# Every second weight block of a one-layer decoder kernel issued by GpSimd instead of SyncE

## The chip, the cores and the metric

The program runs on all 8 cores of one Trainium2 chip. Each core works on 64 of the 512 tokens and reads its own copy of all the weights. The metric is the device time in microseconds (us) of the slowest core; a run is one execution of the program on the eight cores.

## What is computed

One layer of a decoder trunk in float32, on 512 tokens of width 2048. Cut to what matters:

```
n = rms_norm(h, g_mix);  z = n @ w_in            # 2048 x 8704: q | k | v | conv B, C, h | two gates
y_attn = sliding_window_attention(q, k, v, sinks) @ w_attn_o
y_conv = (B * conv3(C * h)) @ w_conv_o
h = h + (sigmoid(ga) * y_attn + sigmoid(gc) * y_conv) @ w_out
h = h + cross_attention(rms_norm(h, g_xattn), rms_norm(mem, g_mem), w_xq, w_xkv, w_xo)   # 256 memory tokens
gu = rms_norm(h, g_ffn) @ w_gate_up              # 2048 x 11264
h = h + (silu(g) * u) @ w_down                   # 5632 x 2048
return rms_norm(h, g_final)
```

Every weight is used once on each core, with 64 rows of tokens as the stationary operand of the matmul and the weight as the moving one. So the whole of the weights, 248 slots of 1 MiB, passes once through each core.

## The kernel before, in words

**The ring.** The host packs all weights into 248 slots of 128 partitions x 2048 float32 (`SLOT`), in the order in which TensorE uses them, two slots to a block (`PER` = 2), 124 blocks in all. A block lies contiguously in memory (16 KiB for each partition), with some 81 KiB of padding behind it. In the core's own memory there is a ring of 16 slots (`RING`), that is 8 blocks. Stages by slot: q 8, kv 4, conv C and h 16, conv B 8, the two gates 16 + 16, memory keys and values 8, conv output 8, attention output 8, merged output 16, cross query 4, cross output 4, gate and up 88, down 44.

**Who loads.** SyncE (SP, L339 to L366) issues every weight load, in block order: it waits until both slots of the block that lay there before are used (`s_used`, L345), then issues one DMA of 2 MiB that signals the block's `s_loaded` (L355). The last block but one (slots 244 and 245) goes in two DMAs of 1 MiB (L347, L348), and the last (slots 246 and 247) in one of 1 MiB and three pieces of 512, 256 and 256 KiB with signals of their own (L351, L353), so that TensorE can start on what has landed. SP also loads the core's own rows of x ahead of all (L341), the 128 rows before them behind the first block (L358), and the memory rows behind block 8, for which it first waits until TensorE has transposed the halo rows (L361, L363). At the end it stores one half of the output (L365). ScalarE issues the constants and parameters (L754, L755) at the start, a small gain vector later, and the other half of the output (L913). GpSimd has no part in the program's work.

**Who uses.** TensorE (L369 on) goes through the slots in order. Before the first matmul of a slot it waits for `loaded(n)`, and its last matmul of the slot signals `s_used` (`narrow` L413, `wide` L388, and in the down projection L701 to L741). In the memory stage (L564 to L597) ScalarE and VectorE first split each weight into a high and a low part (L854, L1062) and VectorE frees the slots (L1068). Behind the last down slot come a short sum of squares (L746), a few small VectorE and ScalarE operations (L904 to L911, L1139 to L1149) and the two stores.

**Order.** Nothing but the ring sets the order: a block is issued when the block eight places earlier has been used.

Of the kernel before, what the change touches and what calls it, by code (L numbers as in the profile page):

```python
# [65 lines left out]
SLOT = 2048  # L66
RING = 16
PER = 2
# [16 lines left out]
SLOTS = S_DOWN + FT  # L85
# [5 lines left out]
LAST_PIECES = ((0, SLOT // 2), (SLOT // 2, SLOT // 4 * 3), (SLOT // 4 * 3, SLOT))  # L91
# [20 lines left out]
def build_program():  # L112
# [13 lines left out]
    def stored(n):  # L126
        return weights_d[n // PER:n // PER + 1, 0:P * PER * SLOT].rearrange("a (p w) -> (a p) w", p=P)
    out_d = nc.dram_tensor("out_folded", [P, D // 2], F32, kind="ExternalOutput").ap()

    with ExitStack() as ctx:  # L130
# [9 lines left out]
        def put(name, shape):  # L140

            offset = used_bytes[0]
            used_bytes[0] += -(-int(np.prod(shape[1:])) * 4 // 32) * 32
            return at(name, offset, shape)
# [5 lines left out]
        def sem(name):  # L150
            return ctx.enter_context(nc.semaphore(name))


        ring = put("ring", [P, RING, SLOT])
# [80 lines left out]
        s_loaded = [sem(f"slots_loaded{i}") for i in range(RING // PER)]  # L235
# [75 lines left out]
        s_last = [sem(f"last_slots_piece{i}_loaded") for i in range(len(LAST_PIECES))]  # L311
# [17 lines left out]
        def used(n):  # L329

            return s_used[n % RING], n // RING + 1

        def slot(n):
            return ring[:, n % RING, :]

        block = ctx.enter_context(nc.Block())


        @block.sync  # L339
        def _(sp):  # L340
            sp.dma_start(h[:, :], x_own_d).then_inc(s_x, 16)  # L341
            for n in range(0, SLOTS, PER):
                if n >= RING:
                    for i in range(PER):
                        sp.wait_ge(*used(n + i - RING))  # L345
                if n == SLOTS - 2 * PER:
                    sp.dma_start(slot(n), stored(n)[:, 0:SLOT]).then_inc(s_loaded[n % RING // PER], 16)  # L347
                    sp.dma_start(slot(n + 1), stored(n)[:, SLOT:2 * SLOT]).then_inc(s_late, 16)  # L348
                    continue
                if n == SLOTS - PER:  # L350
                    sp.dma_start(slot(n), stored(n)[:, 0:SLOT]).then_inc(s_loaded[n % RING // PER], 16)  # L351
                    for (lo, hi), signal in zip(LAST_PIECES, s_last):
                        sp.dma_start(slot(n + 1)[:, lo:hi], stored(n)[:, SLOT + lo:SLOT + hi]).then_inc(signal, 16)  # L353
                    continue
                sp.dma_start(ring[:, n % RING:n % RING + PER, :].rearrange("p a w -> p (a w)"), stored(n)  # L355
                             ).then_inc(s_loaded[n % RING // PER], 16)
                if n == 0:
                    sp.dma_start(x_halo[:, :], x_halo_d).then_inc(s_halo, 16)  # L358
                if n == RING:

                    sp.wait_ge(s_haloT, 4)  # L361
                    for mt in range(MT):
                        sp.dma_start(mem_rows[mt][:, :], mem_d[mt]).then_inc(s_mem[mt], 16)  # L363
            sp.wait_ge(s_y1, 2)
            sp.dma_start(out_d[:, BANK:2 * BANK], y[:, BANK:2 * BANK]).then_inc(s_out[1], 16)  # L365
            sp.wait_ge(s_out[1], 16)  # L366


        @block.tensor  # L369
# [892 lines left out]
```

## Time and profile before

| what | value |
|---|---|
| median of 3 runs | 791.97 us (791.08 to 792.28) |
| the profiled execution's own time | 792.59 us |
| its span on the slowest core (core 4), first to last instruction | 791.1 us |
| spans of the 8 cores | 785.6 to 791.1 us |
| TensorE busy | 613.0 us (77% of the span) |
| read from memory | 263.99 MB |

The span lies inside the execution's own time, with 1.5 us around it. The profiled execution is 0.6 us (0.08%) above the median of the runs. "Busy" counts an engine's instructions, not its waits; the DMA engines are the 16 that move data for the core, whichever engine issued the transfer, and their queues are named by the issuer (q1 is SP's, q10 is ScalarE's). The time from issue to landing of a DMA holds the time that it stands in its queue.

### The profile page before, as it was taken

Reading aid. Unit: us, or ns where it says so; the run is one execution under the profiler, and the core shown is the slowest. Engines: PE = TensorE matmul, PEld = TensorE weight load, DVE = VectorE, ACT = ScalarE, POOL = GpSimd, SP = SyncE. Lnnn points to the kernel's source line nnn. Section 1 sums busy time; section 2 is a strip of 40 time slices with the busy share of each in tenths; the row PEclk is TensorE's granted clock in tenths of the full one; section 3 lists DMA queues with packets and bytes.
Section 4 is the critical chain, followed back from the end, with each engine's and each line's share of the span. In section 5 each row is a group of like instructions: output and inputs, shape, how many; then the busy total and the mean of one; then the engine's idle time right before and its main releaser. Section 6 shows DMA issues by size and latency. Waiting matters only on the chain.

```text
span 791.1 us, 7161 instructions; the slowest of 8 cores (785.6 to 791.1 us)
## 1 busy us (share of the span) xinstructions
PE 613.0 (77%) x2842; PEld 266.9 (34%) x2842; DVE 88.0 (11%) x195; ACT 71.0 (9%) x137; POOL 0.2 (0%) x4
## 2 busy tenths in 40 slices
PE   3899997758779999996798776666657678776656
PEld 1343232213227853524332222222222253223445
DVE  1203000302006641002010000000000001000000
ACT  2003010202004310201220000000000000000000
POOL 0000000000000000000000000000000000000000
PEclk9999989998898898989698899999998888989997
DMA  9999999999999999999999999999999999999993
GB/s 278 334 343 341 339 341 341 339 337 336 336 345 339 343 341 342 341 345 341 345 338 345 342 352 342 344 342 345 339 350 341 340 347 338 347 348 339 345 342 125
DMA packets 19619, 264.96 MB, mean 335 GB/s; under 512 B 2306, under 2 KB 2434, under 8 KB 3204
## 3 DMA queue, kind: packets, MB, share of 16 engines
q1 hardware_dynamic: 19152, 263.99, 97.5%
q10 hardware_dynamic: 436, 0.53, 0.2%
q8 instruction: 23, 0.38, 0.2%
q14 instruction: 8, 0.07, 0.0%
HBM read 263.99 MB, written 0.52 MB: 334 GB/s over the span
## 4 chain that ended last, share of the span: by engine, by line
DMA 69%; PE 28%; issue 1%; ACT 1%; DVE 1%; SPq 0%; DVEq 0%; ACTq 0%
DMA ring<-weights 69%; PE bank L587 6%; PE bank L394 6%; PE bank L419 4%; PE bank L726 2%; PE bank L471 2%; PE bank L457 2%; PE bank L406 2%; PE bank L477 1%; PE bank L452 1%; PE bank L570 0%; PE bank L664 0%; SPq L355 0%; PE bank L553 0%; PE bank L746 0%
## 5 line engine op out<-in xcount | busy, mean ns | idle before, releaser
L419 PE MATMUL bank<-ring,x_t 128*64 128x512 f32 (+1 forms) x960 | 227.3, 626 | 91.2 <-DMA ring<-weights 83.3
L419 PEld LDWEIGHTS bank<-ring,x_t 128*64 128x64 f32 x960 | 84.3, 155 | 225.9 <-issue 221.7
L726 PE MATMUL bank<-ring,hid_t 128*64 128x256 f32 (+1 forms) x528 | 90.4, 494 | 35.6 <-DMA ring<-weights 34.9
L394 PE MATMUL bank<-ring,x_t 128*64 128x512 f32 x256 | 67.9, 680 | 27.1 <-DMA ring<-weights 26.8
L726 PEld LDWEIGHTS bank<-ring,hid_t 128*64 128x64 f32 x528 | 45.9, 148 | 79.4 <-issue 72.1
L394 PEld LDWEIGHTS bank<-ring,x_t 128*64 128x64 f32 x256 | 22.7, 154 | 70.7 <-issue 70.7
L471 PE MATMUL bank<-ring,x_t 128*64 128x512 f32 x128 | 32.5, 655 | 0.0
L587 PE MATMUL bank<-w_hi,mem_hi 128*128 128x512 f32 x64 | 28.2, 441 | 1.7 <-DVE w_lo L1062 1.7
L394 PE MATMUL bank<-ring,merged_t 128*64 128x512 f32 x112 | 27.3, 650 | 0.4 <-ACT merged_t L758 0.4
L587 PE MATMUL bank<-w_hi,mem_lo 128*128 128x512 f32 x64 | 26.7, 417 | 0.0
L587 PE MATMUL bank<-w_lo,mem_hi 128*128 128x512 f32 x64 | 26.7, 417 | 0.0
L898 ACT ACTIVATE silu<-bank,stats 128x512 f32<-128x512 f32 (+1 forms) x6 | 3.9, 652 | 222.8 <-PE bank L419 222.8
L758 ACT ACTIVATE w_hi<-ring 128x512 fp32r<-128x512 f32 x32 | 19.9, 632 | 28.0 <-PE bank L587 28.0
L1062 DVE TENSOR_TENSOR w_lo<-ring,w_hi 128x512 fp32r<-128x512 f32 x32 | 20.5, 682 | 0.0
L1123 DVE SCALAR_TENSOR_TENSOR hid<-bank,stats,silu 128x512 f32<-128x512 f32 (+1 forms) x6 | 4.2, 705 | 131.1 <-PE bank L419 131.1
L1114 DVE COPY hid_t<-bank 128x512 f32<-128x512 f32 (+1 forms) x6 | 3.9, 646 | 121.4 <-PE bank L679 121.4
L477 PE MATMUL bank<-ring,halo_t 128*32 128x512 f32 x128 | 17.2, 661 | 0.0
L471 PEld LDWEIGHTS bank<-ring,x_t 128*64 128x64 f32 x128 | 9.1, 146 | 23.2 <-issue 23.2
L394 PE MATMUL bank<-ring,conv_t 128*64 128x512 f32 x64 | 16.3, 673 | 0.0
L457 PE MATMUL bank<-ring,halo_t 128*128 128x512 f32 x32 | 14.8, 605 | 0.0
L587 PEld LDWEIGHTS bank<-w_hi,mem_hi 128*128 128x128 f32 x64 | 13.1, 205 | 5.0 <-issue 2.9
L394 PEld LDWEIGHTS bank<-ring,merged_t 128*64 128x64 f32 x112 | 8.8, 147 | 17.5 <-issue 17.5
(186 smaller groups left out, 278.5 us busy)
## 6 DMA issues: line engine op xcount, KB each, us to landing
ring<-weights SPq DMA_DIRECT2D x122, 2048.0 KB, 44.0
ring<-weights SPq DMA_DIRECT2D x3, 1024.0 KB, 42.8
mem_rows<-mem_rows SPq DMA_DIRECT2D x2, 1024.0 KB, 43.0
x_halo<-x_halo SPq DMA_DIRECT2D x1, 1024.0 KB, 15.3
h<-x_own SPq DMA_DIRECT2D x1, 512.0 KB, 4.7
ring<-weights SPq DMA_DIRECT2D x1, 512.0 KB, 40.6
ring<-weights SPq DMA_DIRECT2D x2, 256.0 KB, 37.7
out_folded<-y ACTq DMA_DIRECT2D x1, 256.0 KB, 3.1
```

Source lines behind the costliest of these rows:

```text
L394: mm = nc.tensor.matmul(banks[c][half * T:half * T + T, :], left, slot(n)[:, col:col + BANK], start=first, stop=last)
L406: mm = nc.tensor.matmul(banks[c][half * T:half * T + T, :], left(k), slot(n + k)[:, col:col + BANK], start=k == first, stop=k == last)
L419: mm = nc.tensor.matmul(bk[half * T:half * T + T, 0:width], left(k), slot(n)[:, col:col + width], start=k == 0, stop=k == KT - 1)
L452: nc.tensor.matmul(bank[1][part * T:part * T + T, 0:NKV * HD], row(k), slot(n)[:, BANK * i + 256 * part:BANK * i + 256 * part + 256], star ...
L457: mm = nc.tensor.matmul(bank[6][:, :], halo_t[:, k, :], slot(n)[:, BANK * i:BANK * i + BANK], start=k == 0, stop=k == KT - 1)
L471: nc.tensor.matmul(bk[half * T:half * T + T, :], row(k), slot(m)[:, col:col + BANK], start=k == 0, stop=k == KT - 1)
L477: mm = nc.tensor.matmul(bank[3][32 * part:32 * part + 32, :], halo_t[:, k, HALO - 32:HALO], slot(m)[:, col:col + BANK], start=k == 0, stop ...
L587: mm = nc.tensor.matmul(xkv_bank[c][mt][:, :], rows, w[:, j % SPLITS, :], start=k == 0 and i == 0, stop=k == KT - 1 and i == 2)
L726: mm = nc.tensor.matmul(bank[bk][half * T:half * T + T, 0:width], hid_t[:, k, :], slot(n)[:, col:col + width], start=k == 0, stop=k == FT - 1)
L758: return nc.scalar.activation(out, src, ACT.Copy, scale=scale)
L1062: low = nc.vector.tensor_tensor(w_lo[:, j % SPLITS, :], slot(S_MEM + k // 2)[:, col:col + XW], w_hi[:, j % SPLITS, :], ALU.subtract)
L1123: nc.vector.scalar_tensor_tensor(hid[:, i % 2, 0:w], bank[(7, 6)[i % 2]][:, 0:w], rms[5], silu[:, i % 2, 0:w], ALU.mult, ALU.mult).then_in ...
```

## The change

SP's loop now takes every second block (0, 2, 4, ... 122). A new GpSimd (POOL) stream takes the blocks between (1, 3, ... 123), with the same waits on the same slots, the same sizes and the same signals. The last block with its three pieces is GpSimd's, the last but one stays SP's. All other loads stay where they were. TensorE's order and its waits are not touched. `used`, `slot`, `stored` and `LAST_PIECES` are as before.

```diff
--- before.py
+++ after.py
@@ -339,7 +339,7 @@
         @block.sync
         def _(sp):
             sp.dma_start(h[:, :], x_own_d).then_inc(s_x, 16)
-            for n in range(0, SLOTS, PER):
+            for n in range(0, SLOTS, 2 * PER):
                 if n >= RING:
                     for i in range(PER):
                         sp.wait_ge(*used(n + i - RING))
@@ -347,11 +347,6 @@
                     sp.dma_start(slot(n), stored(n)[:, 0:SLOT]).then_inc(s_loaded[n % RING // PER], 16)
                     sp.dma_start(slot(n + 1), stored(n)[:, SLOT:2 * SLOT]).then_inc(s_late, 16)
                     continue
-                if n == SLOTS - PER:
-                    sp.dma_start(slot(n), stored(n)[:, 0:SLOT]).then_inc(s_loaded[n % RING // PER], 16)
-                    for (lo, hi), signal in zip(LAST_PIECES, s_last):
-                        sp.dma_start(slot(n + 1)[:, lo:hi], stored(n)[:, SLOT + lo:SLOT + hi]).then_inc(signal, 16)
-                    continue
                 sp.dma_start(ring[:, n % RING:n % RING + PER, :].rearrange("p a w -> p (a w)"), stored(n)
                              ).then_inc(s_loaded[n % RING // PER], 16)
                 if n == 0:
@@ -364,6 +359,22 @@
             sp.wait_ge(s_y1, 2)
             sp.dma_start(out_d[:, BANK:2 * BANK], y[:, BANK:2 * BANK]).then_inc(s_out[1], 16)
             sp.wait_ge(s_out[1], 16)
+
+
+        @block.gpsimd
+        def _(pool):
+
+            for n in range(PER, SLOTS, 2 * PER):
+                if n >= RING:
+                    for i in range(PER):
+                        pool.wait_ge(*used(n + i - RING))
+                if n == SLOTS - PER:
+                    pool.dma_start(slot(n), stored(n)[:, 0:SLOT]).then_inc(s_loaded[n % RING // PER], 16)
+                    for (lo, hi), signal in zip(LAST_PIECES, s_last):
+                        pool.dma_start(slot(n + 1)[:, lo:hi], stored(n)[:, SLOT + lo:SLOT + hi]).then_inc(signal, 16)
+                    continue
+                pool.dma_start(ring[:, n % RING:n % RING + PER, :].rearrange("p a w -> p (a w)"), stored(n)
+                             ).then_inc(s_loaded[n % RING // PER], 16)
 
 
         @block.tensor
```

## Rows read from the trace of the kernel before

**Rows 1.** Page, parts 2 and 3: the span in 40 slices, and the DMA queues.

```profile
DMA  9999999999999999999999999999999999999993
GB/s 278 334 343 341 339 341 341 339 337 336 336 345 339 343 341 342 341 345 341 345 338 345 342 352 342 344 342 345 339 350 341 340 347 338 347 348 339 345 342 125
...
q1 hardware_dynamic: 19152, 263.99, 97.5%
q10 hardware_dynamic: 436, 0.53, 0.2%
```

**Rows 2.** Windows of 50 us: busy by engine, PE clock, DMA share, GB/s.

```profile
core 4: us, PE busy (x) PEld busy (x) DVE busy (x) ACT busy (x) POOL busy (x), PEclk, DMA share, GB/s
...
50.00:100.00 50.00, 50.00 (x250) 15.55 (x250) 6.76 (x30) 6.54 (x14) 0.00 (x0) 0.94 1.00 341
...
150.00:200.00 50.00, 35.51 (x154) 13.63 (x152) 5.55 (x9) 4.57 (x8) 0.00 (x0) 0.91 1.00 337
...
250.00:300.00 50.00, 50.00 (x217) 33.18 (x217) 26.00 (x48) 14.55 (x23) 0.00 (x0) 0.90 1.00 342
...
450.00:500.00 50.00, 34.73 (x132) 11.84 (x132) 1.44 (x2) 0.69 (x1) 0.00 (x0) 0.90 1.00 345
```

**Rows 3.** Windows view of 20 to 770 us: core 4, and under it core 0.

```profile
20.00:770.00 750.00, 593.16 (x2716) 253.27 (x2716) 84.49 (x184) 65.07 (x128) 0.00 (x0) 0.90 1.00 342
...
core 0: us, PE busy (x) PEld busy (x) DVE busy (x) ACT busy (x) POOL busy (x), PEclk, DMA share, GB/s
20.00:770.00 750.00, 582.91 (x2726) 251.88 (x2726) 84.59 (x184) 65.63 (x130) 0.00 (x0) 0.92 1.00 343
```

**Rows 4.** Waits of SP's queue: waited for, us in total, times, longest us.

```profile
SPq L345 <- PE bank L419: 301.6, 106, 12.6
...
SPq L361 <- PE bank L439: 5.4, 1, 5.4
```

**Rows 5.** Line L355 over the span: its issues, in ns, and issue to landing.

```profile
L355 SPq DMA_DIRECT2D ring<-weights x122: 327/328/728, 1.5 to 726.6; - x122
...
DMA to landing us min/median/max: 12.4/44.0/54.1
```

**Rows 6.** The chain that ended last, its last pieces: start us, us, what.

```profile
726.56 45.34 DMA ring<-weights
771.90 0.14 issue
772.04 12.27 PE bank L726 x96
784.31 1.44 PE bank L746 x12
```

**Rows 7.** Timeline of the start: start us, us, engine, line, operation.

```profile
2.45 20.74 SPq L355 DMA_DIRECT2D ring<-weights  x8
...
14.22 1.29 DVE L940 TENSOR_TENSOR x_t<-bank,params_s 128x512 f32<-128x512 f32 x2 [7.89 <-DMA params_s<-params]
15.73 0.32 PEld L419 LDWEIGHTS bank<-ring,x_t 128*64 128x64 f32 x4 [8.01 <-issue]
```

**Rows 8.** Line L355, issues of the stretch 230 to 290 us alone.

```profile
DMA to landing us min/median/max: 16.2/25.7/44.1
```

**Rows 9.** Line L353, the three pieces of the last slot: issues, in ns.

```profile
L353 SPq DMA_DIRECT2D ring<-weights x3: 1620/4567/5245, 741.0 to 747.3; - x3
```

**Rows 10.** Timeline of the end: two slots of the last stage on TensorE.

```profile
765.34 3.67 PE L726 MATMUL bank<-ring,hid_t 128*64 128x256 f32 x32 [1.83 <-DMA ring<-weights]
```

**Rows 11.** DMA view of 751 to 791 us: GB/s in slices, and the last issue.

```profile
GB/s 360 360 295 377 377 328 344 295 393 377 328 311 319 393 344 303 352 352 303 356 352 322 320 283 285 203 129 72 31 25 27 14 0 0 0 0 0 176 348 0
...
ring<-weights SPq DMA_DIRECT2D x1, 256.0 KB, 35.7
```

**Rows 12.** DMA view of 0 to 60 us: GB/s in 40 slices.

```profile
GB/s 0 91 346 408 224 269 336 280 248 355 311 366 350 339 306 371 317 339 328 360 360 339 306 360 306 339 328 360 339 328 360 333 371 360 339 295 382 339 350 328
```

## The prediction

> **What bounds it now.** I read the page's slices first. The row of the DMA engines' busy share is nine tenths or more in all slices but the last, and their rate stays between 334 and 352 GB/s in every slice but the first and the last; q1, SP's queue, moved 263.99 MB, nearly all of it weights [rows 1]. The windows of 50 us say the same from stage to stage. TensorE is busy for all 50 us in 50 to 100 and in 250 to 300, and for 35 in others, and yet the DMA share is 1.00 and the rate 337 to 345 GB/s in each [rows 2]. So no stage changes the pace: the bytes do. From 20 to 770 us this core moved 342 GB/s, core 0 343, and the other six one of the two [rows 3]. 263.99 MB at 342 GB/s are 771.9 us; one per cent of rate is worth 7.7 us.
>
> The waits of SP's queue show what the issuer does: in its largest group it waits 106 times, 301.6 us, for TensorE to free a slot [rows 4]. That looks like a load stream held up by TensorE, and isn't: a block takes 44.0 us at the median from issue to landing [rows 5], while 2.097 MB at 342 GB/s are 6.1 us. Seven blocks stand in the queue, and a late issue only makes it shorter. The chain of waits, read from its end, confirms it: 45.34 us of DMA, then 12.27 us of TensorE, a short sum, and the few operations and stores [rows 6].
>
> **The change, part by part.** *Issues.* GpSimd takes 62 of 124 blocks: 61 whole ones and the four DMAs of the last. An issue costs SP 0.328 us at the median [rows 5], so 61 x 0.328 = 20.0 us of issuing leaves SP, and the 61 pairs of waits with it. SP spends hundreds of us waiting, the engines never lack a block: worth 0.
>
> *What is behind what.* Before, block n stood behind block n-1 in one queue. Now SP's wait for the halo rows (5.4 us, L361 [rows 4]) holds back its own blocks only; as nothing ran dry behind it, nothing is won. At the start GpSimd's first four blocks compete with x, the halo rows, the constants and the parameters. Today VectorE waits for the parameters until 14.22 us and TensorE's first weight load follows at 15.73 us; the first blocks are issued from 1.5 to 23.2 us [rows 7]. The parameters now share the engines with two queues, not one; an estimate from those rows: a third of the engines in place of half, so half as much time again, some 7 us later. Cover: the seven blocks queued, 44 us. Cost 0; without the cover it would be those 7 us.
>
> *Pairing.* If the engines divide themselves between two full queues, two blocks are under way together and each takes 12.3 us. The earlier of a pair can land up to 6.1 us later than before, TensorE starts it that much later and frees it that much later. This matters only where the queue is short. The shortest is in the memory stage, where TensorE sets the pace: a block issued there lands after 16.2 us at least [rows 8], so without its own 6.1 us there are 10 us of work ahead of it. 10 less 6.1 leaves 4 us: no idle engines, cost 0. This is the thinnest cover; gone, it costs what is missing, once for each of the few blocks of the stage.
>
> *GpSimd's own issue.* No row shows GpSimd issuing a DMA. Nearest is SP's 0.328 us, and in the hold-ups of the last pieces up to 5.2 us [rows 9]; against covers of 10 us in the memory stage and near 40 us elsewhere both ends cost 0.
>
> *The end.* Here order does count. TensorE takes 3.67 us for two slots of the last stage, 1.84 for one [rows 10]. The last piece was issued at 747.3 us [rows 9] and landed 35.7 us later [rows 11], at 783.0; TensorE ended at 784.31 [rows 6], 1.3 us behind it. Now the last block but one comes from SP and the last from GpSimd, side by side. If both end together, slots 245, 246 and 247 are all still to do at the last landing: 3 x 1.84 = 5.5 us, so 5.5 - 1.3 = **4.2 us** more. If SP's runs half a block ahead, it ends when 1 MB of GpSimd's is left, which the engines then move in 3.07 us; TensorE does the three slots from there and ends 5.5 - 3.07 = 2.4 us behind the last landing, **1.1 us** more. If GpSimd's runs ahead, slot 245 is the last to land and the sum is that of the first case; if it runs a full block behind, all is as before, 0. I take 2.7, between the two interleaved cases, because a free slot is given to SP and GpSimd in turn, at different times, but nothing keeps the distance; the ends 0 and 4.2 stay for the range.
>
> *The rate.* Nothing in this trace has two queues with large blocks, so its change is bounded by the rates of this one: windows of 337 and 345 GB/s [rows 2] against 342 make +11.5 us and -6.7 us, the slices of 336 and 352 [rows 1], the first two left out, +13.8 us and -21.9 us. I take 0: eight cores at 342 or 343, through stages of very different TensorE and VectorE work, look like a limit of what lies behind the engines, and the bytes and their piece sizes stay the same.
>
> **Sum.** 792.59 us (the profiled execution; 791.1 of span and 1.5 around it) + 0 + 2.7 = 795.3. That execution lies 0.6 us above the median of the runs, so I forecast **794.7 us**.
>
> **The trace against a rule.** By the rows, two queues could raise the rate or not; a peak of 408 GB/s in a slice of 1.5 us at the start [rows 12] says that the engines can go faster than their 342. The Trainium skill (DMA: Bandwidth & Descriptors, "Issuing engines are not separate DMA queues") says that transfers started by different engines run on the same 16 DMA engines and interleave, and that only the sequencer's issue time is saved. By that the rate term is 0 and no gain is left, since the issue time is covered; by the best slice it would be -21.9 us.
>
> **Rivals.** *Faster: the second queue fills pauses (0.25).* Place: each DMA engine, all through the span. If an engine whose transfer is held up can go on with one from its other queue, the rate rises. For it: those 408 GB/s, and the swing of neighbouring 1 us slices between 295 and 393 late in the span [rows 11], which is what engines look like that are held up now and then, and not at their own limit. Against it: the same 342 to 343 on all cores. Price: between the window of 345 and the slice of 352, -6.7 to -21.9, in the middle -14; with the tail +2.7 **780 us**. It decides from +0.35% of rate on (2.7 of 771.9), which pays for the tail.
>
> *Slower: two streams disturb each other (0.22).* Each engine now alternates between two blocks that lie 2.18 MB apart. For it: the rate moves between 337 and 345 with the same queue and the same sizes, so what is read together seems to matter. Against it: neighbouring blocks overlap in the single queue too. Price: +11.5 to +13.8, say +12, and the tail: **807 us**.
>
> *Slower: GpSimd is late (0.05).* Place: the memory stage, where VectorE is busy 26.0 of 50 us [rows 2] and the cover is 10 us, 4 with pairing. If GpSimd can't prepare a transfer while VectorE works, each of its blocks comes later, and beyond the cover the engines stand idle. If four blocks are each 6 us too late: +24, **819 us**. Against it: it needs hold-ups much longer than any instruction of VectorE. The Trainium skill (SBUF — State Buffer, "SBUF: two separate sides") tells of such a lock: VectorE in a two-port mode keeps GpSimd from writing the descriptors of its transfers. No run here shows it yet.
>
> *The change does not do what it says* would be: one queue is served ahead of the other, so that the blocks don't come in turn. TensorE then waits for the slower queue, the ring holds the faster one back, the bytes still set the pace; this costs the tail of 4.2 us at most and is part of my forecast.
>
> **How the numbers follow.** The forecast (rate within 0.3%, tail 0 to 4.2) has 0.48, and gives 790 to 798. A difference of 0.2%, 1.6 us, is about what a measurement of this kernel can tell from no change, so the bounds are 790.4 and 793.6. Of the forecast's 0.48, 0.03 lies below, 0.17 between and 0.28 above. The faster rival adds 0.25 below, the two slower ones 0.27 above: faster 0.28, same 0.17, slower 0.55. The range runs from 779, the middle of the faster rival, to 809, the slower one with a little more tail; about half of the first, the late GpSimd and the worst of the second are left out, some 0.2. The forecast's own range is 790 to 798.
>
> **What would show it.** Right: two load queues with some 130 MB each, the same 342 GB/s in the windows, DMA share 1.00 throughout, landing times near 44 us for both queues, and a TensorE end 2 to 6 us behind the last landing. The issue term is right if SP's waits shrink and nothing else moves. Wrong, faster: a rate above 343.2 GB/s in the windows from 20 to 770 us on all cores. Wrong, slower: a rate below 341 in them, or slices with the DMA share under nine tenths in the memory stage, where landing times would tell which queue was late.

## The result, and the profile after

The dealt kernel takes **804.77 us** at the median of 10 runs (802.36 to 812.12), the kernel before 792.12 us in 10 runs beside it (790.74 to 794.81). The ratio is 1.0163, with an interval of 1.0137 to 1.0189: 12.7 us slower. The profiled execution took 803.29 us with a span of 801.7 us on core 4, which was also the core that ended last before, with 791.1 us. The 10.6 us between these two spans are what the traces have to explain.

The page of the changed kernel, its slices of the span and its two load queues, answers to [rows 1]:

```profile
DMA  8999999999999978999999999999999999999993
GB/s 262 342 333 326 337 343 343 340 346 341 339 344 346 337 236 263 344 342 347 338 345 350 341 346 345 340 340 341 352 345 342 344 348 345 340 343 335 347 341 143
...
q1 hardware_dynamic: 9792, 133.96, 49.2%
q0 software_dynamic: 9232, 130.03, 47.2%
```

The windows of three stretches, for core 4 (the columns are those of [rows 2]), put a size to it:

```profile
20.00:250.00 230.00, 186.57 (x826) 67.85 (x827) 28.04 (x76) 23.41 (x52) 8.47 (x16) 0.87 1.00 340
250.00:350.00 100.00, 97.88 (x438) 58.56 (x437) 38.65 (x70) 25.93 (x44) 4.24 (x8) 0.91 0.91 304
350.00:770.00 420.00, 303.23 (x1408) 124.65 (x1406) 19.48 (x40) 17.85 (x34) 19.59 (x37) 0.91 1.00 344
```

The rate did not change: 340 and 344 GB/s ahead of and behind one stretch, where the kernel before had 339 and 343 in the same windows of this core (342 from 20 to 770 us [rows 3]). What is new is a hole. In the slices from 280 to 320 us the DMA engines are busy for seven and eight tenths and move 236 and 263 GB/s; in the whole stretch of 250 to 350 us they move 304. That is (342 - 304) x 100 / 342 = 11.1 us of transfer that was not done. The other seven cores move 300 to 333 GB/s in that stretch. It is the memory stage, the place with the thinnest cover, that is, with the least work queued ahead of a block.

A finer DMA view of 240 to 340 us, in 2.5 us slices with the busy share of the DMA engines above and the rate below, shows that the engines have nothing to do, not that they go slower:

```profile
DMA  9999999999999999998389710799999999999999
GB/s 370 334 347 360 334 328 347 354 341 328 344 315 334 341 328 354 341 360 256 151 301 197 308 75 0 223 341 305 295 288 288 295 275 374 354 341 331 387 315 341
```

Why they have nothing to do begins far ahead of it. The loads issued from 100 to 200 us, by SP (line 350) and by GpSimd (line 376), with the times from issue to landing under each, answer to [rows 5]:

```profile
L350 SPq DMA_DIRECT2D ring<-weights x8: 327/327/328, 112.3 to 196.4; - x8
...
DMA to landing us min/median/max: 41.0/44.0/46.1
...
L376 POOL DMA_DIRECT2D ring<-weights x8: 527/529/530, 105.8 to 186.5; - x8
...
DMA to landing us min/median/max: 17.5/21.9/25.9
```

A block of SP still takes 44.0 us, a block of GpSimd only 21.9. GpSimd's stream is 22 us ahead. Page part 6 lists what the two queues carry besides the 61 whole blocks and the split one of each: SP also has x (0.5 MiB), the halo rows (1 MiB) and the memory rows (2 x 1 MiB), and the difference of the queues is 133.96 - 130.03 = 3.93 MB, 3.67 MB of it these loads (the rest is the store of half the output). In these 100 us the two queues moved 17.42 and 16.74 MB, so each gets about half of 342 GB/s, and 3.67 MB are 3.67 / 0.171 = 21.5 us of a queue's time. The queues share the engines evenly, and the distance that SP's small loads once made stays. On the other seven cores it is 16 to 22 us.

TensorE needs the blocks in turn, so SP's stream sets its pace, and GpSimd's blocks lie in the ring and wait. At an unchanged rate a place in the ring comes round every 8 x 6.1 = 49 us. Before, 44 of them were spent in the queue; now the mean of the two queues is (44.0 + 21.9) / 2 = 33, so that by this estimate TensorE uses a block some 11 us later behind its landing than before. Pairing can add to it; by how much isn't shown. The first line below is the memory stage's matmul in the kernel before, the second the same in the changed one; the times behind the durations are the first and the last start:

```profile
L587 PE MATMUL bank<-w_hi,mem_hi x64: 389/432/774, 239.4 to 322.1; 128*128 128x512 f32 x64
```

```profile
L598 PE MATMUL bank<-w_hi,mem_hi x64: 389/432/552, 254.2 to 334.2; 128*128 128x512 f32 x64
```

The stage begins 14.8 us later (8 to 17 on the eight cores, 14.7 on their mean). Core 6, the least late with 8.1 us, moves the most in the stretch of the hole, 333 GB/s, and ends first, after 792.4 us. SP's wait for the halo rows, 6.1 us longer and so by about as much as TensorE starts later (5.9 us, below), answers to the second line of [rows 4] (waited for, us in total, times, longest):

```profile
SPq L356 <- PE bank L450: 11.5, 1, 11.5
```

In the memory stage a block used to have 10 us of other work ahead of it once its own 6.1 us are taken off [rows 8]. The stage and with it the freeing of its slots come 14.8 us later than before, so the cover is gone by 4.8 us, and the queues run empty between the issues of the stage. (The 4.8 us tell that the cover is gone; the loss of 11.1 us does not follow from them.) The dry stretch lets both queues start again from empty, and the distance is gone: blocks issued from 250 to 290 us land after 19.6 and 19.1 us at the median, those from 420 to 560 us after 45.0 and 44.6.

The end is the other half. The chain of waits, its last pieces, answers to [rows 6]; x48 is the count of matmuls:

```profile
738.98 3.69 PE bank L737 x32
743.12 44.99 DMA ring<-weights
788.24 7.03 PE bank L737 x48
```

And the DMA view of 758 to 798 us, in 1 us slices, answers to [rows 11]:

```profile
GB/s 344 393 311 344 360 344 377 328 311 377 377 295 377 344 328 303 352 320 369 303 328 328 352 340 365 324 295 340 336 336 197 41 0 0 0 0 0 0 0 0
```

The block issued at 743.12 us, SP's last half of block 122, and the last piece of GpSimd's, issued at 751.0 us and 39.0 us under way, land within two microseconds of each other, at 788.1 and 790.0. All three last slots, 48 matmuls, are still to do at 788.24. They take 7.03 us, where three times the 1.84 us of a slot [rows 10] are 5.5: TensorE had waited 2.49 us for the block, and its granted clock is 0.50 (1.2 GHz) from 788.2 to 791.2 us and 0.95 from there to their end. From the last landing to the end of the span it takes 801.7 - 790.0 = 11.7 us, where before it took 791.1 - 783.0 = 8.1: 3.6 us more. The last landing itself is 790.0 - 783.0 = 7.0 us later; 7.0 + 3.6 are the 10.6 us. Of the 11.1 us lost in the memory stage some 4 come back at the end: before, the rate fell away over 9 us as one engine after another finished [rows 11]; now it falls within two slices. (The slices from 283 to 14 of before lack 5.9 us of transfer against 342 GB/s, those of 197 and 41 now 1.3.)

Last, the start, which answers to [rows 7]:

```profile
20.14 1.29 DVE L951 TENSOR_TENSOR x_t<-bank,params_s 128x512 f32<-128x512 f32 x2 [13.74 <-DMA params_s<-params]
21.64 0.33 PEld L430 LDWEIGHTS bank<-ring,x_t 128*64 128x64 f32 x4 [13.86 <-issue]
```

VectorE has the parameters 5.9 us later and TensorE's first weight load follows 5.9 us later. Whether this, too, is a cause of the late memory stage is not to be read from the trace; two experiments below answer it.

### The profile page after: what moved, and what is told of

Same layout as the page of the kernel before. It is cut to its first block, busy times and chain, and to the rows that moved or that the text cites. A ratio compares the mean times of both kernels' runs of the same rounds, so it can differ in the third digit from the quotient of the medians.

```text
span 801.7 us, 7161 instructions; the slowest of 8 cores (792.4 to 801.7 us)
## 1 busy us (share of the span) xinstructions
PE 610.3 (76%) x2842; PEld 267.4 (33%) x2842; DVE 88.4 (11%) x195; ACT 71.1 (9%) x137; POOL 34.7 (4%) x69
## 3 DMA queue, kind: packets, MB, share of 16 engines
q1 hardware_dynamic: 9792, 133.96, 49.2%
q0 software_dynamic: 9232, 130.03, 47.2%
## 4 chain that ended last, share of the span: by engine, by line
DMA 68%; PE 28%; issue 1%; DVE 1%; ACT 1%; another core or an unknown queue 1%; SPq 0%; DVEq 0%; ACTq 0%; POOLq 0%
DMA ring<-weights 68%; PE bank L405 6%; PE bank L598 6%; PE bank L430 5%; PE bank L468 2%; PE bank L737 2%; PE bank L417 2%; PE bank L482 2%; PE bank L463 1%; PE bank L488 1%; PE bank L675 0%; PE bank L581 0%; PE bank L564 0%; PE bank L757 0%
## 5 line engine op out<-in xcount | busy, mean ns | idle before, releaser
L430 PE MATMUL bank<-ring,x_t 128*64 128x512 f32 (+1 forms) x960 | 219.9, 609 | 91.4 <-DMA ring<-weights 77.8
L376 POOL DMA_DIRECT2D ring<-weights x61 | 32.4, 532 | 705.3 <-PE bank L430 319.9
```

The costliest lines, as they stand in the source:

```text
L376: pool.dma_start(ring[:, n % RING:n % RING + PER, :].rearrange("p a w -> p (a w)"), stored(n)).then_inc(s_loaded[n % RING // PER], 16)
L430: mm = nc.tensor.matmul(bk[half * T:half * T + T, 0:width], left(k), slot(n)[:, col:col + width], start=k == 0, stop=k == KT - 1)
```

## The experiments

The theory after this reading, **distance**: two queues that are served evenly keep the distance that their unequal bytes make, the ring then holds blocks that can't be used yet, TensorE comes late into the memory stage and the cover there is gone. Against it stood three others: the **late start** of TensorE, **GpSimd late** in the memory stage, and two streams that **disturb** each other.

**GpSimd alone.** Every load moves from SP to GpSimd, in one queue and in the order of before, so that GpSimd issues all through the memory stage:

```diff
-        @block.sync
-        def _(sp):
-            sp.dma_start(h[:, :], x_own_d).then_inc(s_x, 16)
+        @block.gpsimd
+        def _(pool):
+            pool.dma_start(h[:, :], x_own_d).then_inc(s_x, 16)
             for n in range(0, SLOTS, PER):
...
+        @block.sync
+        def _(sp):
             sp.wait_ge(s_y1, 2)
```

> One queue again, but GpSimd's: it issues all that SP issued, in the order of the kernel before. Unequal queues: nothing to run ahead of, 340 GB/s in the memory stage, landing near 44 us, within 0.4% of the kernel before (789 to 795). GpSimd late while VectorE works: every block of the memory stage is GpSimd's, so the dip of 250 to 350 us is deeper than with half of them, 305 GB/s or less, over 800. Late start of TensorE: the parameters share the engines with one queue again, first matmul near 15.8 us, 792.

794.21 us against 793.19 on the same chip, ratio 1.0013 (1.0001 to 1.0025). The windows of its memory stage, core 3:

```profile
250.00:300.00 50.00, 50.00 (x235) 32.37 (x235) 27.30 (x50) 14.56 (x23) 4.23 (x8) 1.00 1.00 341
300.00:350.00 50.00, 42.48 (x200) 18.14 (x198) 2.77 (x4) 4.13 (x8) 5.28 (x10) 1.00 1.00 344
```

VectorE is busy for 27.30 of 50 us, GpSimd issues 8 blocks meanwhile (the fifth column of busy time), and the DMA share is 1.00. GpSimd late falls: it issues all 2 MiB blocks at no loss there.

**The distance reversed.** All four small loads go from SP's queue to GpSimd's, and the blocks stay dealt as they are:

```diff
-            sp.dma_start(h[:, :], x_own_d).then_inc(s_x, 16)
...
+            pool.dma_start(h[:, :], x_own_d).then_inc(s_x, 16)
             for n in range(PER, SLOTS, 2 * PER):
...
+                if n == PER:
+                    pool.dma_start(x_halo[:, :], x_halo_d).then_inc(s_halo, 16)
+                if n == RING + PER:
+                    pool.wait_ge(s_haloT, 4)
+                    for mt in range(MT):
+                        pool.dma_start(mem_rows[mt][:, :], mem_d[mt]).then_inc(s_mem[mt], 16)
```

> x, the halo rows and the memory rows all go to GpSimd: the whole 3.67 MB now lies on the other side. Unequal queues: the mirror image, SP's blocks take 20 to 25 us to landing before the memory stage and GpSimd's 40 to 46, TensorE waits for GpSimd's, the engines run dry in the memory stage again (300 to 315 GB/s there), 801 to 807. GpSimd late while VectorE works: the landing times before the memory stage don't swap, and the loss there stays whichever queue leads. Late start of TensorE: only a change of the time of its first matmul (21.7 us) would change the loss.

808.33 us, ratio 1.0183 (1.015 to 1.0216), a little above what was expected. The loads issued from 100 to 200 us on core 3, which ended last, and the page's slices:

```profile
L349 SPq DMA_DIRECT2D ring<-weights x8: 327/328/328, 107.4 to 193.8; - x8
...
DMA to landing us min/median/max: 21.0/22.7/24.6
...
L368 POOL DMA_DIRECT2D ring<-weights x8: 527/527/528, 102.4 to 190.1; - x8
...
DMA to landing us min/median/max: 42.9/44.2/44.9
```

```profile
GB/s 279 335 339 334 335 333 333 340 343 337 343 339 346 331 197 203 338 344 343 344 344 342 346 345 339 344 346 341 346 346 343 340 347 346 340 349 341 345 338 124
```

On this core it is the mirror image: now SP is 21.5 us ahead, the same 3.67 / 0.171 (17 us on core 2), and the hole is in the same two slices. Which queue is behind doesn't matter. The other six cores are not a mirror image: there TensorE was busy without a pause from 60 to 170 us, at a granted clock of 0.81, and the distance shrank to 2 to 10 us for the loads issued from 200 to 240 us. Both queues ran short there: SP's blocks landed after 17 us at the least and GpSimd's after 22 to 30, where core 3 has 21.0 and 42.9. It looks as if a queue that runs short loses its lead; no edit tried this by itself.

**Only the memory rows moved.** The 2.10 MB of memory rows go to GpSimd, so that SP carries 1.57 MB of small loads and GpSimd 2.10:

```diff
-                if n == RING:
...
-                        sp.dma_start(mem_rows[mt][:, :], mem_d[mt]).then_inc(s_mem[mt], 16)
...
+                if n == RING + PER:
+                    pool.wait_ge(s_haloT, 4)
+                    for mt in range(MT):
+                        pool.dma_start(mem_rows[mt][:, :], mem_d[mt]).then_inc(s_mem[mt], 16)
```

> Unequal queues (theory): SP carries 3.67 MB that GpSimd does not (x 0.52, halo rows 1.05, memory rows 2.10), so GpSimd's blocks run some 21 us ahead of SP's, the ring fills with blocks that TensorE can't use yet, and the DMA engines run dry in the memory stage. With the 2.10 MB of memory rows moved to GpSimd the difference is 0.5 MB the other way: before 240 us both queues take 30 to 45 us to landing and not 44 against 22, the windows of 250 to 350 us move 340 GB/s and not 302 and 306, and the time falls from 804.8 to between 794 and 799 (the end stays 4 to 6 us later than in the kernel before). GpSimd late while VectorE works (rival): the memory stage is as before, 302 and 306 GB/s stay, 804. Late start of TensorE (rival): nothing changes at the start, 804.

This missed: 803.45 us, ratio 1.0133 (1.012 to 1.0146), where the queues were thought to be nearly even. They were not. Over the loads issued from 100 to 200 us SP's land after 24.2 us at the median and GpSimd's after 33.9: a distance of 10 us with SP ahead on core 3, where 0.52 MB would make 3. So the bytes alone don't give the distance to a few us. Here, too, it is 8 to 10 us on the six cores where TensorE was busy without a pause from 60 to 170 us at 0.81, 6 on cores 4 and 5, at 0.94 and 0.97, and 4 to 6 on all for the loads issued from 200 to 240 us. Windows of two cores, 0 and 4, in the memory stage:

```profile
250.00:300.00 50.00, 50.00 (x201) 40.05 (x202) 31.13 (x59) 17.70 (x28) 0.53 (x1) 0.80 0.88 305
```

```profile
250.00:300.00 50.00, 50.00 (x235) 35.59 (x236) 30.90 (x57) 17.36 (x28) 1.58 (x3) 1.00 0.99 337
```

At the shorter distance the hole stays on cores 0 and 1 (305 and 293 GB/s) and is all but gone on the other six (334 to 344). The two differ in the granted clock: 0.80 against 0.98 to 1.00 (1.00 is the upper of its levels, 2.4 GHz, all through the window). The time was lost at the end as well: core 3 has no hole, and ended at 801.9 us all the same, 12.8 us behind its last landing.

**Parameters first.** SP and GpSimd wait for the parameters before their first load:

```diff
+            sp.wait_ge(s_params, 16)
             sp.dma_start(h[:, :], x_own_d).then_inc(s_x, 16)
...
+            pool.wait_ge(s_params, 16)
             for n in range(PER, SLOTS, 2 * PER):
```

> The changed kernel, but both SP and GpSimd wait for the parameters before their first load, so TensorE starts early, and the bytes on the queues and their order stay. Late start of TensorE: with the first matmul at 10 to 14 us and not 21.7 the memory stage keeps its cover, 340 GB/s in 250 to 350 us, 793 to 798. Unequal queues: GpSimd still runs ahead by some 21 us, the dip stays (300 to 312 GB/s), 804 to 809 with the few us at the start in which nothing is loaded. GpSimd late while VectorE works: the dip stays as well, 804 to 809.

808.22 us, ratio 1.0168 (1.014 to 1.0196), with slices of 241 and 235 GB/s in the memory stage. As a test it failed: TensorE's first weight load is at 20.50 us on the slowest core, not early, since the weights now start later. It says nothing on the late start, but something on the clock. On cores 4 and 5 the queues are 19 us apart for the loads issued from 200 to 240 us, the clock from 250 to 350 us is 1.00 and 0.98, and the hole is there, 326 and 316 GB/s. Core 4:

```profile
250.00:350.00 100.00, 97.78 (x470) 57.32 (x468) 38.65 (x70) 25.86 (x44) 4.75 (x9) 1.00 0.95 326
```

**The late start alone.** The kernel before, with one queue, in which ScalarE waits for x ahead of the parameters:

```diff
             act.dma_start(consts[:, :], consts_d).then_inc(s_consts, 16)
+            act.wait_ge(s_x, 16)
             act.dma_start(params[:, :], params_d).then_inc(s_params, 16)
```

> The kernel before, one queue, but ScalarE issues the parameters only after x has landed, so that TensorE starts some 4 to 8 us later, as in the changed kernel (21.7 us for its first weight). The run that was to start TensorE early did not do so (its first weight matmul stood at 21 us), so this asks the question from the other side. Late start of TensorE: the memory stage then begins some 6 us later or more, 320 GB/s or less in 250 to 350 us, 797 or more on a chip where the kernel before takes 792. Unequal queues: the one queue lands its blocks at the same times, the memory stage begins near 238 us, 340 GB/s, within 0.3% of the kernel before.

790.0 us against 790.52, ratio 0.9993 (0.9983 to 1.0003). TensorE's first weight matmul is at 18.45 us (2.6 us later than before on the mean of the cores), the memory stage begins at 237.5, and the windows of 250 to 350 us have 341 and 346 GB/s. It moved the start by less than half as much as the dealing does, so alone it doesn't close the case; the kernel with even queues below does, as it starts later still.

**One block of memory rows each.** The first goes to SP, the second to GpSimd, so SP carries 2.62 MB of small loads and GpSimd 1.05:

```diff
-                    for mt in range(MT):
-                        sp.dma_start(mem_rows[mt][:, :], mem_d[mt]).then_inc(s_mem[mt], 16)
+                    sp.dma_start(mem_rows[0][:, :], mem_d[0]).then_inc(s_mem[0], 16)
...
+                if n == RING + PER:
+                    pool.wait_ge(s_haloT, 4)
+                    pool.dma_start(mem_rows[1][:, :], mem_d[1]).then_inc(s_mem[1], 16)
```

> The two blocks of memory rows, 1.05 MB each, one on SP and one on GpSimd: SP now carries 1.57 MB more than GpSimd and not 3.67. With both on GpSimd (the run before) SP's blocks ended up ahead instead, so the distance should now be near the middle. Unequal queues: before 240 us the two queues' median times to landing are within 15 us of each other, all cores move 335 GB/s or more in 250 to 350 us, and what is left is the end: 794 to 798. If dealing to two queues costs something in the memory stage whatever the distance, some cores still fall to 320 GB/s or less there, and the time stays over 800.

799.06 us against 789.95, ratio 1.0101 (1.0073 to 1.0129). 1.57 MB more on SP are 1.57 / 0.171 = 9.2 us, and over the loads issued from 100 to 200 us the distance is 7 to 9 us on six cores and 15 on cores 4 and 5. The loss falls with it, from 1.6% to 1.0%. That the six agree with the bytes may be chance: on them, and not on cores 4 and 5, TensorE was busy without a pause from 60 to 170 us at 0.81. Windows of two cores, 0 and 6:

```profile
250.00:300.00 50.00, 50.00 (x236) 34.16 (x236) 28.76 (x53) 16.14 (x26) 1.58 (x3) 1.00 1.00 342
```

```profile
250.00:300.00 50.00, 50.00 (x204) 37.97 (x204) 30.36 (x56) 17.06 (x27) 1.06 (x2) 0.81 0.88 303
```

As in the kernel with the memory rows moved, cores at a clock of 0.99 or 1.00 in this stretch have no hole, or a small one (329 to 346 GB/s), and cores at 0.81 to 0.83 have one (293 to 303). Two of these four, cores 6 and 7, have no more distance than the cores without a hole. TensorE is busy for all of the 50 us on either; at 0.81 it does 204 matmuls in them, at 1.00 236, and the slots come free that much later.

**The same, with the last eight blocks on SP alone.** From here on a function says which queue has a block, and each queue has its own semaphores:

```diff
+        s_pool = [sem(f"pool_loaded{i}") for i in range(RING // PER)]
+        def on_pool(n):
+            return n // PER % 2 == 1 and n < 232
...
-            for n in range(0, SLOTS, 2 * PER):
+            for n in [n for n in range(0, SLOTS, PER) if on_pool(n) == False]:
```

> As the run beside it (one block of memory rows on each queue), and the last 8 blocks all on SP, in order, as in the kernel before. Unequal queues plus end: no dip in the memory stage and an end as before, some 8 us from the last landing to the end of the span and not 10 to 12; 790 to 795. If the later end comes from somewhere else than the order of the last blocks, 794 to 798 as without it.

799.13 us, ratio 1.0094 (1.0059 to 1.013), above what was expected. The end is mostly that of before (7.6 to 10.7 us from the last landing to the end of the span), but the page, of core 7, has slices of 268 and 289 GB/s in the memory stage: of the two costs, that one is left, at a distance of 4 to 9 us. In 250 to 300 us cores 6 and 7, at a clock of 0.81, move 323 and 300 GB/s and the other six, at 0.98 to 1.00, 330 to 348.

**Dealt in the first half alone.** GpSimd has every second block up to block 59, SP everything else:

```diff
-            return n // PER % 2 == 1 and n < 232
+            return n // PER % 2 == 1 and n < 120
```

> Only the first 60 blocks are dealt to the two queues (all small loads on SP, as in the changed kernel), the other 64 are SP's alone. Unequal queues: the dip of the memory stage is there as in the changed kernel (near 305 GB/s in 250 to 350 us), the end is that of the kernel before (8 us from last landing to the end of the span): 798 to 803. If the loss were a cost of GpSimd's queue all through the span, half of it, 798, with no more in the memory stage than elsewhere.

797.85 us, ratio 1.0091 (1.0063 to 1.0119), just below what was expected. The end is as before (7.3 to 9.6 us), the hole is there, and again the clock parts the cores, here cores 1 and 4:

```profile
250.00:300.00 50.00, 50.00 (x235) 34.99 (x235) 30.35 (x56) 17.11 (x27) 1.58 (x3) 1.00 0.99 344
```

```profile
250.00:300.00 50.00, 50.00 (x205) 38.48 (x205) 30.35 (x56) 17.05 (x27) 1.06 (x2) 0.81 0.89 307
```

All 3.67 MB of small loads are SP's here, as in the changed kernel, and yet the distance over the loads issued from 100 to 200 us is 7 to 9 us on every core and not 22. So after the first 100 us it is not the bytes alone that set it. On all eight cores TensorE has no pause from 60 to 170 us, at 0.81 (core 4 below; in the changed kernel it is busy for 98 to 105 of these 110 us, at 0.87 to 0.93), and both queues run short: GpSimd's blocks land after 17 us at the least and SP's after 27 to 29, where core 4 of the changed kernel has 17.5 and 41.0.

```profile
60.00:170.00 110.00, 110.00 (x495) 35.01 (x496) 15.06 (x43) 15.75 (x39) 4.24 (x8) 0.81 0.99 339
```

**Dealt in the second half alone.** The other way round, every second block from block 60 on:

```diff
-            return n // PER % 2 == 1 and n < 232
+            return n // PER % 2 == 1 and n >= 120
```

> Only the last 64 blocks are dealt, the first 60 are SP's alone, as in the kernel before. Unequal queues: no dip in the memory stage, no start that is late, and of the change only the end is left, 10 to 12 us from the last landing to the end of the span: 793 to 797. If the loss were a cost of GpSimd's queue all through the span: 798.

800.19 us, ratio 1.0122 (1.0091 to 1.0153), above what was expected. The memory stage has no hole (342 to 345 GB/s in 250 to 350 us), and the last landing is where it was, at 778.7 to 782.2 us. All of the loss is at the end: 12 to 17 us from the last landing to the end of the span, where 10 to 12 were expected. Page part 6 (blocks, KB each, us to landing), and in another fence the timeline of core 3:

```profile
ring<-weights SPq DMA_DIRECT2D x91, 2048.0 KB, 43.3
ring<-weights POOLq DMA_DIRECT2D x31, 2048.0 KB, 20.4
```

```profile
769.31 22.78 PE L753 MATMUL bank<-ring,hid_t 128*64 128x256 f32 x172
```

GpSimd's queue joins empty while SP's is full, so the distance is some 20 us here too, and it stays to the end: the last blocks land far out of turn, and TensorE has 172 matmuls to do in one piece, of 22.78 us and at a granted clock of 0.81, behind a late block of SP. With the distance kept, the end is worse. In the changed kernel the dry memory stage had taken the distance away before the end came.

**Even queues, last blocks on SP.** The kernel with the last eight blocks on SP, with one edit, x moved to GpSimd's queue:

```diff
-            sp.dma_start(h[:, :], x_own_d).then_inc(s_x, 16)
...
+            pool.dma_start(h[:, :], x_own_d).then_inc(s_x, 16)
```

> One block of memory rows each, x on GpSimd too, last 8 blocks on SP: against the run with one block of memory rows each this moves another 0.5 MB, some 6 us of distance, so that the blocks of the two queues should land nearly in turn (GpSimd's 0 to 5 us ahead of the middle between SP's, where that run had 8 to 16). Unequal queues: TensorE reaches the memory stage between 238 and 243 us and not 245 to 254, all cores move 335 GB/s or more in 250 to 350 us, the end is as before; within 0.5% of the kernel before. If dealing has a cost of its own, some cores still reach the memory stage at 245 us or later and the ratio stays near 1.009.

788.78 us against 790.52, ratio 0.9989 (0.9974 to 1.0004): as fast as the kernel before, not clear of no change. The loads issued from 100 to 200 us (core 1), the memory stage's windows and its matmul:

```profile
L362 SPq DMA_DIRECT2D ring<-weights x8: 327/328/328, 107.6 to 192.8; - x8
...
DMA to landing us min/median/max: 42.7/44.8/46.0
...
L390 POOL DMA_DIRECT2D ring<-weights x9: 527/527/528, 102.6 to 198.3; - x9
...
DMA to landing us min/median/max: 41.6/43.9/45.4
```

```profile
250.00:300.00 50.00, 50.00 (x235) 31.06 (x235) 25.13 (x46) 13.30 (x21) 2.11 (x4) 1.00 0.99 343
```

```profile
L615 PE MATMUL bank<-w_hi,mem_hi x64: 389/397/504, 238.4 to 313.0; 128*128 128x512 f32 x64
```

The two queues land after the same time, the memory stage begins at 238.4 us as before (236 to 239 on all cores), the rate in it is 341 to 347 GB/s on every core, and the end takes 7.6 to 8.3 us from the last landing. TensorE's first weight load is at 21.5 to 22.8 us, as late as in the changed kernel (21.3 to 23.2), so the late start falls as a cause. GpSimd issues 58 blocks between SP's 64, so dealing as such costs nothing, and pairing with no distance costs nothing either. This is the edit that settles the cause: dealt, late in its start, but with even queues, the kernel has no hole. The clock in the stage is 1.00 on all its cores, but it isn't the clock alone that did it: the kernel before had 0.90 there on core 4 and no hole [rows 2], the changed one, 22 us apart, has the hole at 0.94, and the kernel with the parameters first has it at 1.00. Two executions of which only spans and mean clocks are listed say the same: one of the kernel before took 790.05 us with cores 4 to 7 at 0.79 to 0.80 and their spans at 787.0 to 788.1, and one with even queues took 791.78 us with cores 0 to 3 at 0.79 to 0.82 and their spans at 785.1 to 789.9. A low clock without a distance cost a few us at most.

**Less cover, one queue.** The kernel before with a ring of 12 slots in place of 16, which takes two blocks, 12.3 us, of cover away:

```diff
-RING = 16
+RING = 12
```

> The kernel before, one queue, with a ring of 12 slots and not 16: two blocks fewer ahead, 12.3 us less cover everywhere. If the cover of the memory stage is what the changed kernel used up (10 us by the rows of before), the DMA engines run dry there and only there: 300 to 330 GB/s in 250 to 350 us, 340 elsewhere, and the time rises by 2 to 8 us. If TensorE's lateness in that stage isn't what stops the loads, the rate stays at 340 GB/s in it and the time does not change.

793.73 us against 790.52, ratio 1.005 (1.0029 to 1.0071). Windows of core 6:

```profile
250.00:300.00 50.00, 50.00 (x236) 31.13 (x236) 25.26 (x47) 13.30 (x21) 0.00 (x0) 1.00 0.90 305
300.00:350.00 50.00, 41.14 (x176) 17.40 (x172) 2.77 (x4) 4.13 (x8) 0.00 (x0) 0.93 1.00 340
```

A hole in the same place with one queue, SP alone and the clock at 1.00, on every core more or less (293 to 331 GB/s). 12.3 us less of cover against the 10 that there are cost 3.2 us. This bears out the cover that the prediction had read.

## Why the prediction was wrong

It forecast 794.7 us and no more than 798 in its own case. That it gave slower the largest chance came true, and in part for its reason, the end; that its wide range, to 809, holds the time is luck, owed to a rival whose cause was not there. By its steps:

- **Issues: held.** SP still waits for hundreds of us; GpSimd's issue, which no row of before showed, takes 0.53 us, and 61 of them cost nothing. One queue of GpSimd alone is 1.0 us from the kernel before.
- **What is behind what: half of it failed.** The start came as forecast, the first weight load 5.9 us later where some 7 was the estimate, and its cover held. But the step looked at what SP's wait for the halo rows holds back and not at how many bytes stand in each queue: 3.67 MB of small loads stay with SP, and they are 21.5 us of distance.
- **Pairing: the step that failed.** It put the lateness at one block, 6.1 us, against a cover of 10 us, and so left 4 us and a cost of 0. The cover was read rightly (the ring of 12 slots shows it), and so was the place. The lateness was 14.8 us on core 4, for it is not bounded by one block: the distance of the queues fills the ring with blocks that can't be used yet. The term was 0 and measured 7.0 us at the last landing, after some 4 of its 11 came back.
- **The change does not do what it says: priced wrongly.** The prediction saw that one queue could be ahead, that the ring would hold the faster one back, and wrote "this costs the tail of 4.2 us at most". This is what happened, and its price was the tail and the cover of the memory stage.
- **GpSimd's own issue: held**, as above.
- **The end: right in size.** 2.7 us were taken, with 4.2 as the worst; it measured 3.6 on core 4, and on the mean of the cores from 7.84 us to 11.2, 3.3. It was the worst of the cases, all three slots to do, and they took 7.03 us where 5.5 was worked out, as the first 3 us went at a granted clock of 0.50. Only in kernels that keep their distance to the end, as the one dealt from block 60 on, is the bound of 4.2 far too low.
- **The rate: right.** 344 GB/s from 350 to 770 us with two queues against 343 there before. By the rule of the Trainium skill that was weighed (DMA: Bandwidth & Descriptors, "Issuing engines are not separate DMA queues") no gain of rate was to be had, and the trace agrees, here and at 788.78 us with even queues.

The sum shows the same: of the 10.6 us of span, 2.7 were forecast; 0.9 are missing at the end and 7.0 at the last landing. Of the rivals, the faster one did not come. The slower one of two disturbing streams named 807 us, close to what was measured, but for a reason that is not there: its sign, a rate below 341 GB/s from 20 to 770 us, does show (337 on core 4), yet by the hole alone, with 340 ahead of it and 344 behind, and with even queues the rate is 341 to 347 through the same stage. GpSimd late has the right place and the wrong queue, as SP's blocks were the late ones. The sign that the prediction set for being wrong, a DMA share under nine tenths in the memory stage, is what the page shows.

**What stays open** is what lowers the granted clock, and how much of the loss it carries in the kernels with a small distance. Distance and clock both count, as the cores of the profiled executions show for 250 to 350 us. At a clock of 0.97 to 1.00, cores of even queues move 343 to 345 GB/s, cores 2 to 11 us apart (loads issued from 200 to 240 us) 331 to 342, and the two 19 us apart 316 and 326. At 0.80 to 0.82, cores 3 to 10 us apart move 296 to 333. No edit changed the clock alone. Open, too, is what sets the distance besides the bytes: on the cores where TensorE had pauses between 60 and 170 us it was 15 to 22 us where the bytes give 21.5, 15 where they give 9.2, 6 where they give 3, and under 2 at the even queues, where they give 3 as well.

## What to carry to other kernels

Before a stream is dealt to two queues, add up everything that each queue carries: queues that are served evenly keep a difference as a distance, here 3.67 MB or 22 us, as long as neither runs short. That distance is taken out of the prefetch, and it is to be set against the cover of the stage that has the least, not against the mean of the span. And with the DMA share at 1.00 the second queue had nothing to win here: made even, it came out at a ratio of 0.9989 with 1 inside the interval.

## What the runs showed of the hardware

- Two queues, one issued by SP and one by GpSimd, were served so evenly (17.42 and 16.74 MB in 100 us) that a distance of 22 us held over the issues of 100 to 200 us within a few us (core 4: GpSimd's landing 17.5 to 25.9 us, SP's 41.0 to 46.1). Where TensorE had no pause from 60 to 170 us, at 0.81, the same bytes left 7 to 9 us.
- TensorE's granted clock, as a mean of a core over the span, was lower in kernels whose queues had a distance: 0.88 to 0.91 in the executions of the changed one, 0.78 to 0.92 with all small loads on GpSimd, and 0.92 to 0.94 in nine of twelve with even queues. One execution of the kernel before had 0.79 to 0.80 on four cores as well. What in the feeding the clock answers to wasn't tried.
- A GpSimd issue of a 2 MiB block takes 0.53 us, an SP issue 0.33, and neither grew in the memory stage, where VectorE is busy for more than half of the time.
